# Inverting softmax sums on VectorE: a full-width reciprocal, or 16 columns between two 32x32 transposes

## What was changed

Where one reciprocal ran over 32x512 sums, four steps of VectorE now make the same tile. A transpose in 32x32 blocks writes the 16 blocks of sums to a buffer Z. A reciprocal inverts in place the first column of each block, 16 columns on 32 partitions. A second transpose reads these columns, each repeated 32 times, and writes R, the inverse of each query's sum on 32 rows. The multiplications by R stay. Each step waits for the one before it. Z and R are now one buffer each for all heads, where R alternated between the two, and the wait for the previous head's multiplications moves to just before R is written.

```diff
-                    if hh > 1:
-                        e.wait_ge(s_y, hh - 1)
...
-                    R, Y = rec(a, h), ym(a, h // 2)
+                    R, Y, Z = rec(a, 1), ym(a, h // 2), rec(a, 0)
                     den, num, o = (64, 0, 0) if h % 2 == 0 else (0, 32, 64)
-                    e.reciprocal(out=R, in_=ps[den:den + 32, :]).then_inc(s_vc, vc.tick())
+                    first = Z.rearrange("p (b c) -> p b c", c=32)[:, :, 0:1]
+                    e.transpose(out=Z, in_=ps[den:den + 32, :]).then_inc(s_vc, vc.tick())
+                    e.wait_ge(s_vc, vc.n)
+                    e.reciprocal(out=first, in_=first).then_inc(s_vc, vc.tick())
+                    e.wait_ge(s_vc, vc.n)
+                    if hh > 0:
+                        e.wait_ge(s_y, hh)
+                    e.transpose(out=R, in_=first.broadcast_to([32, 16, 32])).then_inc(s_vc, vc.tick())
                     e.wait_ge(s_vc, vc.n)
                     e.tensor_tensor(out=Y[o:o + 32, :], in0=ps[num:num + 32, :], in1=R, op=ALU.mult)
                     e.tensor_tensor(out=Y[o + 32:o + 64, :], in0=ps[num + 32:num + 64, :], in1=R, op=ALU.mult).then_inc(s_y, 1)
```

## The program it belongs to

```python
def swiglu(x, w_gate, w_up, w_down):
    return (jax.nn.silu(x @ w_gate) * (x @ w_up)) @ w_down
...
        sc = (jnp.einsum('bqhd,bkhd->bhqk', qn, k_nope)
              + jnp.einsum('bqhd,bkd->bhqk', qp, k_pe)).astype(jnp.float32) * scale
...
        sc = jnp.where(mask[None, None], sc, -1e30)
        p = jax.nn.softmax(sc, axis=-1).astype(v.dtype)
        return jnp.einsum('bhqk,bkhd->bqhd', p, v)
...
    f = swiglu(rms_norm(h, g_ffn1_pre[l]), w_ffn1_gate[l], w_ffn1_up[l], w_ffn1_down[l])
    h = h + 0.5 * rms_norm(f, g_ffn1_post[l])
    m = hybrid_mixer(rms_norm(h, g_mix_pre[l]), positions, ...)
    h = h + rms_norm(m, g_mix_post[l])
    f = swiglu(rms_norm(h, g_ffn2_pre[l]), ...)
    h = h + 0.5 * rms_norm(f, g_ffn2_post[l])
```

## The kernel as it stood

| | value |
|---|---|
| median of 3 executions | 3081.72 us |
| lowest, highest | 3075.72, 3307.19 us |
| profiled execution | 3077.88 us |
| span of its slowest core | 3076.1 us |
| TensorE busy | 2787.5 us (91%), mean granted clock 0.973 |
| VectorE busy | 1587.1 us (52%) |
| ScalarE busy | 1788.3 us (58%) |
| chain that ended last | TensorE 62%, VectorE 12%, of which the reciprocal L1808 is 2.6% of the span |
| granted clock, 1150 to 1450 us, 1450 to 2000 us, 2000 to 2840 us | 0.93, 0.96, 0.98 |

### Its profile

One profiled execution on the slowest core, in us unless ns is written; L12 is line 12 of the kernel. 1 busy time (PEld: TensorE's weight loads), 2 busy tenths in 40 slices (PEclk: granted clock), 3 DMA queues, 4 the chain that ended last, 5 costly groups with the idle time before them and its releaser, 6 DMA issues.

```text
span 3076.1 us, 46376 instructions; the slowest of 8 cores (3050.1 to 3076.1 us)
## 1 busy us (share of the span) xinstructions
PE 2787.5 (91%) x12506; PEld 1273.1 (41%) x12760; DVE 1587.1 (52%) x2299; ACT 1788.3 (58%) x2950; POOL 323.4 (11%) x473
## 2 busy tenths in 40 slices
PE   7899898999999986888978889899999999899997
PEld 3344343444444432333433344344444444444443
DVE  4245655564655559558746646426435425425442
ACT  2245756565666655447557566475585686598321
POOL 1002011110202031031031100000000000000000
PEclk9999999999999998999989999999999999999998
DMA  9995767575666764854753744625535424423664
GB/s 175 225 245 165 211 162 202 150 203 154 179 181 172 190 182 123 198 171 131 192 146 102 220 129 160 190 89 169 162 94 174 137 77 160 135 69 118 197 213 144
DMA packets 180516, 499.65 MB, mean 162 GB/s; under 512 B 24012, under 2 KB 24268, under 8 KB 179192
## 3 DMA queue, kind: packets, MB, share of 16 engines
q1 hardware_dynamic: 153840, 399.62, 41.9%
q0 software_dynamic: 25856, 96.00, 15.4%
q10 hardware_dynamic: 576, 1.05, 0.1%
HBM read 455.70 MB, written 108.27 MB: 183 GB/s over the span
## 4 chain that ended last, share of the span: by engine, by line
PE 62%; DMA 12%; DVE 12%; issue 6%; ACT 5%; POOL 1%; SPq 0%; DVEq 0%; ACTq 0%; another core or an unknown queue 0%; POOLq 0%
PE ps L1197 20%; PE ps L1212 17%; PE ps L1168 7%; PE ps L1177 6%; PE ps L1222 6%; DMA AR<-gu1b 3%; PE ps L1295 3%; DVE AR L1808 3%; DMA AR<-h 2%; DMA AR<-gu 2%; DMA AR<-dn 2%; DVE AR L1655 1%; PE ps L1140 1%; DVE AR L1658 1%; DMA gu1b<-AR 1%
## 5 line engine op out<-in xcount | busy, mean ns | idle before, releaser
L1197 PE MATMUL ps<-AR 128*128 128x512 bf16 x5499 | 1352.2, 384 | 112.0 <-DVE AR L1835 50.6
L1197 PEld LDWEIGHTS ps<-AR 128*128 128x128 bf16 x5632 | 550.5, 99 | 769.4 <-issue 166.1
L1379 ACT ACTIVATE AR<-ps 128x512 bf16<-128x512 f32 (+3 forms) x1152 | 622.4, 565 | 183.4 <-PE ps L1168 141.5
L1212 PE MATMUL ps<-AR 128*128 128x512 bf16 x2739 | 704.7, 381 | 12.2 <-DMA AR<-dn 7.6
L1168 PE MATMUL ps<-AR 96*128 96x512 bf16 (+4 forms) x1152 | 423.1, 367 | 57.7 <-ACT AR L1379 34.3
L1177 PE MATMUL ps<-AR 128*96 128x512 bf16 (+3 forms) x1152 | 422.2, 366 | 15.4 <-DVE AR L1811 15.0
L1212 PEld LDWEIGHTS ps<-AR 128*128 128x128 bf16 x2816 | 274.8, 98 | 327.7 <-issue 23.9
L1835 DVE SCALAR_TENSOR_TENSOR AR<-AR,ps 128x512 f32<-128x512 f32 x198 | 135.8, 686 | 388.0 <-ACT AR L1496 386.2
L1808 DVE RECIPROCAL AR<-ps 32x512 f32<-32x512 f32 x64 | 214.6, 3353 | 207.0 <-PE ps L1177 205.6
L1831 DVE TENSOR_TENSOR AR<-AR,ps 128x512 bf16<-128x512 f32 x154 | 105.4, 685 | 315.5 <-ACT AR L1494 176.8
L1334 ACT ACTIVATE AR<-ps 128x512 f32<-128x512 f32 x192 | 113.9, 593 | 241.8 <-PE ps L1295 118.6
(11 more groups left out here) (138 smaller groups left out, 2210.3 us busy)
## 6 DMA issues: line engine op xcount, KB each, us to landing
AR<-gu2b SPq DMA_DIRECT2D x176, 512.0 KB, 4.2
AR<-gu1b SPq DMA_DIRECT2D x132, 512.0 KB, 6.0
AR<-dn2b SPq DMA_DIRECT2D x128, 352.0 KB, 3.0
AR<-dn1b SPq DMA_DIRECT2D x112, 352.0 KB, 3.6
h<-AR SPq DMA_DIRECT2D x128, 256.0 KB, 4.9
AR<-h SPq DMA_DIRECT2D x128, 256.0 KB, 5.1
AR<-xT SPq DMA_DIRECT2D x116, 256.0 KB, 6.8
AR<-woutb SPq DMA_DIRECT2D x32, 512.0 KB, 4.1
```

Source lines behind the costliest of these rows:

```text
L1197: ins = e.matmul(ps, lhsT=Wv[:, o:o + 128], rhs=XN[kc], start=kc == 0, stop=kc == 7)
L1212: ins = e.matmul(ps, lhsT=Wv[:, o:o + 128], rhs=HID[j], start=j == 0, stop=j == 21)
L1379: e.activation(out=pt(a, t)[:, qlo:T], in_=ps[:, qlo:T], func=AF.Exp, scale=SCALE).then_inc(s_p, 1)
```

## Forecast, written ahead of the run

TensorE was taken to bound the kernel, VectorE mattering only where TensorE waits. Savings of 16 and 20 us, a few lost to ScalarE waits, a few perhaps regained by clock: about 35 us off 3081.7, so 3046 us, range 3018 to 3080.

## Measured

Change in run time: -1.1%.

| | before | after |
|---|---|---|
| median | 3079.14 us | 3044.5 us |
| ratio to before, 95% interval | 1 | 0.9886 (0.9867 to 0.9904) |
| profiled execution | 3077.88 us | 3040.14 us |
| mean of its 8 core spans | 3063.1 us | 3027.4 us |
| TensorE's waits, mean of 8 cores | 241.9 us | 216.3 us |

The kernel is 1.1% faster, with an interval clear of 1. The slowest core is another one in each execution, so causes are read from means over the 8 cores of a profiled execution.

What follows compares the result with a forecast made beforehand.

Steps and rivals of the forecast that it cites:

- The price of the new steps: In each head's inversion on VectorE: about 1.9 us in place of 3.35 us, 93 us less of VectorE's time in all.
- The rival: In the inversion: slow transposes at 1.7 us each keep the chain as long plus gaps, about 3090 us; no chance stated.
- TensorE bounds the kernel where the change acts: At the heads' inversions: VectorE's time matters only where TensorE waits for it; no size of its own.
- The 23.9 us of TensorE's waits: Before value matmuls (15.0 us) and the output projection (8.9 us): 17 waits lose up to 1.45 us each, say 16 us.
- some 20 us from the 17 feed-forward waits: TensorE's 50.6 us of waits for feed-forward VectorE work: most counted as behind a reciprocal, losing some 20 us.
- the clock: TensorE's granted clock, 0.93 to 0.96 where it stalls most: a few microseconds may come back from a higher one.
- The waits on ScalarE: TensorE's waits right beside, 34.3 us in 35 waits: a few microseconds of the gain go to them.

## Looking back

### Why the time was predicted well, and where its reasons were not

**The outcome and its cause.** The time forecast was 3046 us and 3044.5 us was measured, a ratio of 0.9886. The main cause is that a head's inversion takes 1.40 us less of VectorE's time (2.06 us for 3.46 us, with the gaps between its steps): with extra transposes ahead of it that made it 3.56 us long, the ratio to the kernel before was 0.9992. It counts in full where VectorE sets the pace, in the first two of eight attention tiles. There VectorE was busy for 92% and 91% of the time, and each head-to-head step became 1.47 and 1.50 us shorter, 20.8 us together out of the 35.7 us by which the mean of the 8 core spans fell.

**The price of the new steps was nearly right.** The prediction put two transposes at 0.69 us each, the small reciprocal at 0.16 us, two more gaps at 0.17 us each and a head's saving at 1.45 us. Measured: 0.713, 0.707 and 0.252 us, gaps of 0.11 and 0.17 us more than before, and 1.40 us saved. The rival, that a transpose of four-byte elements or one with repeated columns is slow, did not happen. The Trainium skill, "Vector Engine (DVE) Microarchitecture Reference", section 3.8, says that the 32x32 reorder array is pipelined to one element a cycle in each lane. The traces agree in so far as a transpose runs at about the rate of a plain pass: the transpose of 512 columns took 713 ns beside 682 ns for a plain multiplication of the same tile, and 384 columns took 579 ns, which makes (713 - 579) / 128 = 1.05 ns a column.

**The step that failed: "TensorE bounds the kernel where the change acts".** It holds late, where TensorE was busy for 98% of a stretch of tile 5, but not in tiles 0 and 1. With the same extra transposes moved behind the head's multiplications, so that the head was released as early as in the changed kernel while VectorE had its old load, tile 0 took 70.2 us, as long as the 70.1 us before, and the kernel kept a ratio of 0.9941. Earlier release alone is worth 9 to 13 us of mean span. The rest needs VectorE's time itself. The 23.9 us of TensorE's waits that carried the name of the head's last multiplication did fall, to 3.2 us on the slowest core and from 24.0 to 3.9 us as a mean of 8 cores (the prediction took 16 us off), but in tile 0 they and TensorE's waits for the feed-forward's VectorE work are one sum under two names: 4.7 + 18.9 us before, then 23.4 us all under the second name with the release alone.

**The mis-sized term: some 20 us from the 17 feed-forward waits.** These are TensorE's waits for the feed-forward's VectorE work, 50.6 us on the slowest core before. The prediction took their length of about 3 us for a sign of a reciprocal ahead of them. They fell from 47.3 to 40.0 us as a mean of 8 cores, by 7.3 us, of which 7.0 us in tiles 0 and 1. With the inversion cut to a single transpose (0.8 us), 35.6 us still stood. Four of the 17, 15.25 us together, had no reciprocal near; VectorE was waiting for loads and doing other work of its order. What the rest hang on stays open.

**The term that filled the gap: the clock.** TensorE's waits fell by 25.6 us (241.9 to 216.3 us), but the mean span by 35.7 us. The prediction allowed "a few" microseconds for a higher granted clock. The other 10.2 us are TensorE's busy time, which for the same number of matmuls fell from 2798.1 to 2788.0 us as a mean of 8 cores. The granted clock rose over the same executions, from 0.974 to 0.977 over the whole span and from 0.93 to 0.99 in tile 1. All of these are mixes of the two levels, 1.2 and 2.4 GHz; before the change the engine had stood idle in 14 waits for the feed-forward's VectorE work and the head's last multiplication, of up to 6.3 us, between 1158 and 1470 us on the slowest core. With the inversion 3.56 us long the clock was 0.93 in tile 1 and the busy time 2799.0 us again, so both went with the waits. If all the time at the lower level fell on work, the loss was (1 - 0.9743) x 3063 = 79 us and is (1 - 0.9769) x 3027 = 70 us, an estimate of 9 us, close to the 10.2 us. No run held the clock and changed the waits alone, so that all of the 10.2 us is the clock's is argued from these two figures and not shown.

**The waits on ScalarE did not grow** (34.3 us before, 34.7 us after, mean of 8 cores); the few microseconds set aside for them were not needed. The total came out within 2 us because a term that was too large (20 us for 7 us) was made up by two that were too small (16 us for 20 us, and a few microseconds for the clock where TensorE's busy time gave 10 us). That closeness is luck.

### What to carry to other kernels

Before pricing a shorter step by the waits that bear its name, look at the busy share of every engine in the stretches where it runs: where its engine was above 90% here and TensorE was not, each copy counted in full whatever the waits were called. From tile 2 on it counted in part: 1.0 us a head in tile 2, where VectorE was busy for 75%, and 0.2 us a head later, where TensorE was close to full. A wait that is as long as a suspected step is not proof that the step is behind it; the timeline of the engine waited for takes one look. When many rows of a tile hold the same values, invert one of them and spread the result, if a transpose costs no more than a plain pass.

### What the runs showed of the hardware

The reciprocal's time grows steeply with its columns: 252 ns for 16 columns (in SBUF, one column in 32) and 3353 ns for 512 (from PSUM), so (3353 - 252) / 496 = 6.25 ns a column, an estimate from two points and about six times the 1.05 ns of a transpose. The Trainium skill, "VectorE: DVE Perf Modes", section "First, the fixed hardware budget", says that the reciprocal is an iterative divide with a repeat count of 8. An operation that works on each column several times fits the trace, and the measured factor is about six, not eight.

A transpose whose input repeats each of 16 columns 32 times took 707 ns, about as long as one that reads 512 separate columns (713 ns from PSUM; 702 ns from SBUF in the kernel with the extra transposes behind the multiplications).
